# Two idle tiles hold one expert's down weights each, and the last down weights of layer 0 come in by column halves

**Trace summary.** The page is one execution under the profiler, slowest core; times in us unless marked ns, Lnnn a source line. Parts: engine busy times, 40 slices in busy tenths (PEclk is TensorE's granted clock), DMA queues, the critical chain, the costliest instruction groups (busy, mean ns, idle before and its releaser), DMA issues.

```text
span 768.3 us, 16054 instructions
## 1 busy us (share of the span) xinstructions
PE 672.0 (87%) x6342; PEld 398.2 (52%) x6358; DVE 286.9 (37%) x753; ACT 258.4 (34%) x599; POOL 45.9 (6%) x48
## 2 busy tenths in 40 slices
PE   7899999999857658768999999899989999984995
PEld 5798454565424424534444544556546656552552
DVE  6898921351101001001421635735334333431334
ACT  6589615541101101011302233563323322321224
POOL 2580001000000000000000000020000000000000
PEclk9999999999989889898999999999999999997899
DMA  8546539999999999999990673059999923999981
GB/s 229 159 164 224 153 119 423 362 367 419 419 421 420 422 420 420 420 420 403 380 335 0 243 279 136 0 219 401 421 419 422 417 111 144 422 419 421 421 363 55
DMA packets 64478, 238.45 MB, mean 310 GB/s; under 512 B 21776, under 2 KB 23968, under 8 KB 39840
## 3 DMA queue, kind: packets, MB, share of 16 engines
q1 hardware_dynamic: 63520, 237.38, 78.2%
q10 hardware_dynamic: 896, 0.22, 0.1%
HBM read 235.49 MB, written 2.10 MB: 309 GB/s over the span
## 4 chain that ended last, share of the span: by engine, by line
PE 57%; SPq 18%; DMA 12%; ACT 6%; DVE 5%; issue 2%; DVEq 0%; ACTq 0%
SPq L463 14%; PE ps L2119 12%; PE ps L2223 10%; PE ps L2029 6%; PE ps L2184 6%; PE ps L2099 5%; DMA ring<-in_moe_w_up 4%; DMA ring<-in_moe_w_down 4%; DMA hT<-in_moe_w_up 4%; PE ps L2139 3%; SPq L461 3%; PE ps L1882 2%; PE ps L2286 2%; PE ps L2297 2%; ACT work L865 2%
## 5 line engine op out<-in xcount | busy, mean ns | idle before, releaser
L2119 PE MATMUL ps<-ring,work 128*32 128x256 f32 x1504 | 126.8, 418 | 30.9 <-DMA ring<-in_moe_w_gate 11.5
L2119 PE MATMUL ps<-work 128*32 128x256 f32 x864 | 93.2, 417 | 22.4 <-DMA ring<-in_moe_w_up 7.6
L2119 PEld LDWEIGHTS ps<-ring,work 128*32 128x32 f32 x1504 | 72.5, 120 | 70.7 <-issue 49.8
L1621 DVE TENSOR_TENSOR work<-ps,work 128x256 f32<-128x256 f32 x21 | 12.9, 612 | 191.3 <-PE ps L2119 191.3
L2119 PEld LDWEIGHTS ps<-work 128*32 128x32 f32 x864 | 50.9, 120 | 54.7 <-issue 38.9
L2184 PE MATMUL ps<-ring,work 128*32 128x512 f32 x464 | 69.0, 595 | 6.7 <-issue 6.0
L2099 PE MATMUL ps<-work,xr 128*128 128x128 bf16 x736 | 66.4, 220 | 1.8 <-DVE work L1528 1.8
L2099 PE MATMUL ps<-work 128*128 128x128 bf16 x368 | 63.9, 220 | 0.0
L2099 PEld LDWEIGHTS ps<-work,xr 128*128 128x128 bf16 x736 | 57.4, 98 | 9.2 <-issue 4.1
L2029 PE MATMUL ps<-ring,work 128*128 128x512 f32 x128 | 57.0, 598 | 1.6 <-ACT work L926 1.1
L2223 PE MATMUL ps<-ring,hT 128*128 128x512 f32 x128 | 56.7, 596 | 0.4 <-ACT hT L747 0.4
(11 more groups left out here) (356 smaller groups left out, 1052.8 us busy)
## 6 DMA issues: line engine op xcount, KB each, us to landing
ring<-in_moe_w_down SPq DMA_DIRECT2D x22, 2048.0 KB, 25.3
ring<-in_moe_w_gate SPq DMA_DIRECT2D x21, 2048.0 KB, 19.6
ring<-in_moe_w_up SPq DMA_DIRECT2D x16, 2048.0 KB, 30.6
work<-in_moe_w_up SPq DMA_DIRECT2D x12, 2048.0 KB, 20.0
work<-in_moe_w_gate SPq DMA_DIRECT2D x9, 2048.0 KB, 31.0
work<-in_moe_w_down SPq DMA_DIRECT2D x8, 2048.0 KB, 23.3
ring<-in_ssm_w_glu SPq DMA_DIRECT2D x4, 2048.0 KB, 9.1
ring<-in_attn_w_qkv SPq DMA_DIRECT2D x4, 2048.0 KB, 26.9
```

The costliest lines, as they stand in the source:

```text
L2119: ins = mm(ps[s, 6 + j // 2, 0:256], xg[:, k, s], pairs[slots[e // 2]][e % 2][:, k, :], start=(k == 0), stop=(k == KD - 1))
```

**Starting point.**

| what | value |
|---|---|
| median of 3 runs | 770.45 us (767.58 to 771.04) |
| the profiled execution, its own time | 770.5 us |
| its span, granted TensorE clock | 768.3 us, 0.958 of full |
| TensorE matmuls busy | 672.0 us, 87% |
| 64 projection matmuls of a pass, as in layer 1 at 539.09 us | 3.62 us |
| DMA, over the span | 238.45 MB, 310 GB/s |
| DMA from 184.0 to 314.6 us (experts of layer 0) | busy all the time, 420 GB/s |
| TensorE in the same stretch | busy 94.44 of 130.60 us, clock 0.90 |
| DMA from 360 to 400 us (attention weights, rows of 2 KB) | busy all the time, 381 GB/s |
| DMA issue of quartet 1's down weights, layer 0 | at 162.99 us, after the issue before it at 150.78 us |

**Computes.**

```python
for i in range(DEPTH):                      # 2
    h = rms_norm(x, norm_mix_g[i])
    x = x + (s5_mixer(h, ...) if i % 2 == 0 else diff_attention(h, ...))
    h = rms_norm(x, norm_ffn_g[i])
    x = x + hier_moe(h, ...)                # group router, then top 2 of the group's 8 experts
return rms_norm(x, final_norm_g)

# hier_moe, per group g of 8 experts
gate = einsum('td,edf->tef', t, w_gate[g])
up   = einsum('td,edf->tef', t, w_up[g])
hid  = silu(gate) * up * combine[:, g, :, None]
out += einsum('tef,efd->td', hid, w_down[g])
```

**Modification.**

- In layer 0 at quartet 1, and in layer 1 at quartets 2, 4 and 6, the down weights of the quartet's first expert (1 MB) go to another tile: to `x` in layer 0, to `gains` in layer 1. They are issued ahead of the wait for the ring place of the quartet's first down unit, after a wait of their own; that place takes only the second expert's half. The order of the ring's places is as before.
- The final norm's weights, which lie in `gains`, are loaded after quartet 6 of layer 1 instead of before layer 1's experts.
- The down weights of layer 0's last quartet come in eight pieces of 0.5 MB: first the columns 0 to 511 of all four experts, then the columns 512 to 1023. The pass of that quartet gathers ahead of gate, runs five matmuls on constants ahead of up, starts down on the first columns, and scatters these before the second ones. The copy of the first half of x waits only for the first scatter.

```diff
         halves.append((x[:].rearrange("p a n -> p (a n)"), hT[:].rearrange("p k t -> p (k t)")))
         pairs = [[v.rearrange("p (k f) -> p k f", k=KD) for v in both] for both in halves]
         downs = [[v.rearrange("p (k n) -> p k n", k=2) for v in both] for both in halves]
+
+        APART = {(0, 1): (halves[SPLIT1][0], 16), (1, 2): (halves[SPLIT][0], 32), (1, 4): (halves[SPLIT][0], 48), (1, 6): (halves[SPLIT][0], 64)}
+
+        def down_of(l, q, e, slots):
+
+            if e == 0 and (l, q) in APART:
+                return APART[l, q][0].rearrange("p (k n) -> p k n", k=2)
+            return downs[slots[e // 2]][e % 2]
 
...
-                if slot_of(i) in (SPLIT, SPLIT1):
+                if j == 4 and (l, q) in APART:
+                    sp.dma_start(halves[slot_of(i)][1], src[:, 1, :]).then_inc(here, 16)
+                elif slot_of(i) in (SPLIT, SPLIT1):
...
+            def passed(l, q):
+
+                if (l, q) not in through:
+                    sp.wait_ge(cum_ready, l + 1)
+                    through[l, q] = passes_through(sp, l, q)
+                return through[l, q]
+
+            def apart(l, q, j):
+
+                if j != 4 or (l, q) not in APART:
+                    return
+                if q <= 2:
+                    sp.wait_ge(x_free, l + 1)
+                else:
+                    sp.wait_ge(down_done, passed(l, q - 2) * 2 + 1)
+                src = a["moe_w_down"][l].rearrange("g e r c -> (g e) (r c)")[QE * q, :].rearrange("(p n) -> p n", p=P)
+                sp.dma_start(APART[l, q][0], src).then_inc(apart_in, 16)
...
-            for i in range(9, 6 * NQ):
+            for i in range(9, 6 * NQ - 2):
+                apart(0, i // 6, i % 6)
                 freed(i)
                 whole(0, i // 6, i % 6)
+            last_pair = (unit(0, NQ - 1, 4), unit(0, NQ - 1, 5))
+            for i in last_pair:
+                freed(i)
+            rows = a["moe_w_down"][0].rearrange("g e r c -> (g e) r c")
+            for half in range(2):
+                for n, i in enumerate(last_pair):
+                    e0 = E - QE + 2 * n
+                    cut = slice(512 * half, 512 * half + 512)
+                    dst = places[slot_of(i)].rearrange("p (e k n) -> p e k n", e=2, k=2)[:, :, :, cut]
+                    for e, here in enumerate((last_half, landing(i)[0]) if half else (first_columns, first_columns)):
+                        sp.dma_start(dst[:, e], rows[e0 + e, :, cut].rearrange("(p k) n -> p k n", k=2)).then_inc(here, 16)
             for c in range(8):
                 freed(unit(0, NQ, c))
                 if c < 6:
...
-            sp.wait_ge(x_new, 2)
-            sp.wait_ge(x_late, 2)
-            sp.dma_start(gains[:, 1, :], a["final_norm_g"].partition_broadcast(P)).then_inc(s_gain, 16)
             for i in range(6 * NQ):
+                apart(1, i // 6, i % 6)
                 freed(unit(1, 0, i))
                 if i == 8:
                     sp.wait_ge(wo_done, 4)
                 whole(1, i // 6, i % 6)
+            sp.wait_ge(down_done, passed(1, 6) * 2 + 1)
+            sp.dma_start(gains[:, 1, :], a["final_norm_g"].partition_broadcast(P)).then_inc(s_gain, 16)
             for tt in range(TT):
...
-                    dve.wait_ge(scat1, total + 1)
+                    dve.wait_ge(scat0, total + 1)
                     for tt in range(TT):
                         dve.tensor_copy(x[:, tt, 0:512], ps[:, 2 * tt, :]).then_inc(x_new, 1)
...
+                def scatter(half, n):
+
+                    pe.wait_ge(y1_ready if half else y0_ready, n + 1)
+                    for tt in range(TT):
+                        ins = mm(ps[:, 2 * tt + half, :], swT[:, P * tt:P * tt + P],
+                                 yy[:, 512 * half:512 * half + 512], start=False, stop=True, skip_group_check=True)
+                    ins.then_inc(scat1 if half else scat0, 1)
...
+                        by_halves = l == 0 and q == NQ - 1
                         pe.wait_ge(xg_low, n + l + 1)
                         if l == 1:
                             pe.wait_ge(y0_ready, n)
+                        if by_halves:
+                            pe.wait_ge(xg_high, n + l + 1)
+                            pe.wait_ge(sel_ready, 2 * n + 4 * l + 4)
+                            gather(range(KD))
                         project_pair(q, 0, gate_done, n + l + 1)
                         if l == 1:
                             pe.wait_ge(y1_ready, n)
+                        if by_halves:
+                            keep_clock(7, 5)
                         project_pair(q, 2, gu_done)
                         if closing:
                             scatter_parts(m0 + p, (0,))
                             turn_hid(n, True)
                             scatter_parts(m0 + p, (1,))
+                        elif by_halves:
+                            turn_hid(n)
                         else:
                             if l == 1:
                                 scatter_parts(m0 + p)
@@ -2173,16 +2230,26 @@
...
-                        slots = wait_landed(q, 4)
+                        if by_halves:
+                            pe.wait_ge(first_columns, 64)
+                            slots = [slot_of(unit(l, q, 4)), slot_of(unit(l, q, 5))]
+                        else:
+                            slots = wait_landed(q, 4)
+                            if (l, q) in APART:
+                                pe.wait_ge(apart_in, APART[l, q][1])
                         pe.wait_ge(back_ready, n + 1)
                         if l == 1 and not closing:
                             pe.wait_ge(w_kept, m0 + p + 1)
                         for half in range(2):
+                            if by_halves and half == 1:
+                                scatter(0, n)
+                                pe.wait_ge(last_half, 32)
+                                wait_landed(q, 4)
                             for k in range(2):
                                 for e in range(QE):
                                     s = slice(32 * e, 32 * e + 32)
                                     ins = mm(ps[s, 6 + half, :], hidT[:, P * k + 32 * e:P * k + 32 * e + 32],
-                                             downs[slots[e // 2]][e % 2][:, k, 512 * half:512 * half + 512],
+                                             down_of(l, q, e, slots)[:, k, 512 * half:512 * half + 512],
                                              start=(k == 0), stop=(k == 1))
                             ins.then_inc(down_done, 1)
                         if closing:
@@ -2190,12 +2257,9 @@
                             pe.wait_ge(sel_ready, 2 * n + 4 * l + 4)
                             gather(range(KD))
                         if l == 0:
-                            for half, (y_here, scat) in enumerate(((y0_ready, scat0), (y1_ready, scat1))):
-                                pe.wait_ge(y_here, n + 1)
-                                for tt in range(TT):
-                                    ins = mm(ps[:, 2 * tt + half, :], swT[:, P * tt:P * tt + P],
-                                             yy[:, 512 * half:512 * half + 512], start=False, stop=True, skip_group_check=True)
-                                ins.then_inc(scat, 1)
+                            if not by_halves:
+                                scatter(0, n)
+                            scatter(1, n)
```

More of the change, by code:

```diff
@@ L299, in build @@
         g_psum, g_kept = sem("g_psum"), sem("g_kept")
+        apart_in = sem("apart_in")
         raw_turned, half_squares, high_ready, left_ready, middle_ready, scaled = (
@@ L333, in build @@
             sem(n) for n in ("down_done", "y0_ready", "y1_ready", "scat0", "scat1"))
+        first_columns, last_half = sem("first_columns"), sem("last_half")
         back_ready, x_new, x_free = sem("back_ready"), sem("x_new"), sem("x_free")
@@ L535, in freed @@
                 l, q, j = int(last > 6 * NQ), at // 6, at % 6
-                if (l, q) not in through:
-                    sp.wait_ge(cum_ready, l + 1)
-                    through[l, q] = passes_through(sp, l, q)
+                passed(l, q)
                 if j < 2:
```

**Predicted.** It took most of both mixtures of experts as bound by DMA at 420 GB/s, so only filling idle queue time helps; 2.5 + 2.5 + 2.5 = 7.5 us gave 763 us, range 759.5 to 767.5 us.

**Effect.** Faster: a run takes 1.0% less time than it did.

With the change the kernel took 762.27 us (median of 5 runs, 759.6 to 764.12), the kernel before 769.11 us beside it (767.58 to 771.04). The medians lie 6.8 us apart. The ratio over all the runs is 0.9899, with a 95% interval of 0.9872 to 0.9925, which is 7.8 us fewer, between 5.8 and 9.8. The profiled execution was the fastest of the five (759.6 us, span 757.4), so its span is 10.9 us under the one of before, more than the change brings in the median. The trace is therefore read by stages, from one event to the next, and not by the spans.

A forecast was written before the change was run, and what follows sets the result against it.

The forecast's parts named there:

- three terms of 2.5 us each: The gap in layer 0, the gap in layer 1 and layer 0's last pass would each save 2.5 us.
- Bytes over bandwidth as the price of a place: In each gap of the DMA, layers 0 and 1, 1.05 MB moved early at 420 GB/s would save 2.5 us.
- Two of the four places worth nothing: The tiles at quartets 2 and 6 of layer 1 are filled while the queue is busy anyway, and give nothing.
- The last pass: Layer 0's last quartet: second columns still bound down, but less work behind their landing saves some 2.5 us.
- The step's own terms: Layer 0's last pass: 3.6 us matmuls, 0.7 us copying behind the landing instead of 7.3 us; 2 KB rows cost perhaps 0.8 us.
- The clock: Layer 0's last pass: gathering and five fillers ahead of up should keep the clock; up took 5.99 us, usually 3.6.

**Why the prediction was right.**

The forecast was 763 us by three terms of 2.5 us each; the kernel took 762.27 us, 6.8 us less by the medians and 7.8 us by the ratio of the runs (5.8 to 9.8).

**The main cause.** Twice the DMA queue, which sets the time of both mixtures of experts, stood still because the place for its next transfer was still taken, and each time one expert's down weights (1.05 MB) now go to an idle tile ahead of that wait. The two gaps gave 2.65 us each by the trace: in layer 0 the last up weights are reached 185.8 instead of 188.4 us behind the first gate pass (mean of the kernels with and without the place), in layer 1 the awaited up weights 64.7 instead of 67.3 us behind the start of quartet 3's last pass. With the place in layer 0 alone the kernel had a ratio of 0.9975 (0.9959 to 0.9990), with the one at quartet 4 alone 0.9983 (0.9964 to 1.0001), and the trace shows that second gain where the total leaves it inside its noise. The third part is the last pass of layer 0, 2.27 us by the trace and a ratio of 0.9967 (0.9955 to 0.9979) alone. The three add up to 7.6 us.

**Bytes over bandwidth as the price of a place.** The step said 1.05 MB at 420 GB/s, 2.5 us in each gap. It held, 0.15 us small. The gap in layer 0 moved 353 GB/s afterwards where it had moved 167, and the one in layer 1 lasted 20.6 us instead of 23.2. The gap in layer 0 was only just long enough for the transfer (about 2.7 us of DMA time were lost in it), and its length varies: with the place in layer 0 alone the same window moved 249 GB/s, and the gain there was no smaller.

**Two of the four places worth nothing.** The step said that the places at quartets 2 and 6 are filled while the queue is busy anyway. With those two alone the ratio was 1.0001 (0.9981 to 1.0020), and the DMA stood still as long as before (23.3 us against 23.2).

**The last pass.** The step said that the second columns' landing would still bound down, that pieces with rows of 2 KB would cost 0.8 us, and that 2.5 us would be won because less work stands behind that landing. Down waited for the second columns until 10.84 us behind up, against 9.90 before for whole units: 0.9 us. The gain was 2.27 us. The step's own terms, 7.3 us behind the landing before, 4.3 after and 0.8 for the short rows, come to 2.2 and not to 2.5 us. Measured, down, copy and scatter behind the landing fell from 7.28 to 4.62 us, 2.66 and not 3.0; but the copy of x and its transposes behind them, which the step counted at nothing, fell from 3.10 to 2.55 us, as the first half of x is copied earlier. That these errors offset each other is luck. The landing also bound down by less than it sounds: TensorE waited 0.28 us for the second columns, so by an estimate from that row a landing however early would have won no more than those 0.28 us. What the prediction did not see is how the parts hang together. With the column halves alone, gathering behind up as before, the pass was 0.6 us longer than before (20.88 against 20.28 us from up to the first projection, ratio 1.0004): TensorE came to down 9.1 us behind up and had no use for an early half. With the gathering and the fillers moved ahead but whole units, it was 1.65 us longer (21.93 us, ratio 1.0027, 1.0002 to 1.0051): TensorE waited 4.8 us for the down weights, the granted clock was 0.64 in that wait and 0.68 in down behind it, and down took 5.28 instead of 3.64 us. Only together do they gain: TensorE is ready 5.8 us behind up and has the first half of the columns to work on until the second lands, with the clock at 1.00.

**The clock.** The step said that gathering and fillers would keep it for up. They did, the two moved together: 3.6 us instead of 5.99, at a granted clock of 1.00 instead of 0.60. Since the second columns bind behind it, this was not won as time of its own; it is what makes TensorE early enough. The Trainium skill, in "TensorE: Matmul & The Clock Gate", section "HAM oscillation — how this bites in real kernels", tells of this pattern, a wait for data that makes the next matmuls start at half clock; the traces agree, with 5.28 us for down, at a granted clock of 0.68, behind a wait of 4.8 us.

**What was larger in the profiled spans than in the medians.** The two profiled spans differ by 10.9 us. Of this, 1.64 us is the clock of 64 up matmuls in layer 1 behind the long wait, 4.90 against 6.54 us. Over all kernels they took 4.9 to 6.5 us, each in one profiled execution: 6.09 to 6.54 us in the three kernels whose layer 0 is unchanged, 4.90 to 5.25 us in four of the five others and 6.23 us in the fifth. The times speak against its being the change's: with the place in layer 0 alone the kernel won 1.9 us (0.8 to 3.2), which has no room for that place's 2.65 us and 1.5 us of clock besides. What decides it was not found. A further 0.5 us lies before the first gate pass and 0.7 us between the projection and quartet 3's last pass, both inside the scatter of the other kernels.

**What to carry to other kernels.**

In this kernel an extra buffer in a full ring was worth its bytes over the bandwidth, once for each time that the queue stood still, and only if it belonged to the very transfer that the queue was stuck at and a wait for the DMA stood behind it; so find in the issue order which transfer that is before looking for space. Of four places here the two at such a transfer gave 2.65 us each and the two others nothing. Splitting the last transfer paid only because the engine that uses it was early, and making the engine early paid only because it had something to do until the transfer landed: alone they lost 0.6 and 1.65 us, together they won 2.27.

**What the runs showed of the hardware.**

Rows of 2 KB were slower than rows of 8 KB on the same busy queue. The window of layer 0's last down weights after, in eight pieces with rows of 2 KB, and a window of the same weights before, in whole units with rows of 8 KB, while the up matmuls ran:

```profile
343.60:355.20 11.60, 8.22 (x88) 3.98 (x88) 2.78 (x8) 1.63 (x5) 0.00 (x0) 1.00 1.05 386
```

```profile
347.95:353.95 6.00, 6.00 (x66) 3.20 (x67) 0.00 (x0) 0.00 (x0) 0.00 (x0) 0.60 1.01 419
```

386 against 419 GB/s, with the engines' share at 1.05 and 1.01. The pieces are also smaller, 0.5 instead of 2 MB. That this is not the cause was not tested by itself, but the attention's weights, in units of 2 MB with rows of 2 KB, moved 381 GB/s before (360 to 400 us), which speaks for the rows. The Trainium skill, in "DMA: Bandwidth & Descriptors", section "Specifications", has 512 B as the smallest transfer for line rate; here 2 KB rows stayed 8% under the 8 KB ones, and the measurement decides.

A wait of TensorE can cost more than itself: in the kernel with the new order and whole down units, 4.8 us of waiting added 1.64 us to the down matmuls behind it (5.28 instead of 3.64 us, granted clock 0.68). I had priced waits by their length alone.
